# Triangular inverse by 32x32 substitution on VectorE, float32r expert queries, and a new order of the late modulation and the gates

### What does this kernel compute?

```python
# x (1, 1024, 1024); 4 delta heads of 128; chunks of 64; 8 expert heads, 128 keys, top 16
mod = silu(c) @ ada_w + ada_b               # shift1, scale1, gate1, shift2, scale2, gate2
h = rms_norm(x, norm1_gain) * (1 + scale1) + shift1
dn_qkv, dn_a, dn_b, dn_z, sw_q, sw_k, sw_v, g_dn, g_sw = split(h @ w_in)
dn_qkv = silu(causal_depthwise_conv(dn_qkv, conv_w))
# gated delta rule, per chunk and head
lower = where(strict, (kb @ k.T) * gam, 0)
t_inv = triangular_solve(eye + lower, eye)  # unit lower triangular inverse
u = t_inv @ (v * beta); w = t_inv @ (kb * exp(g))
# scan over chunks: v_new = u - w S; o = q S + a v_new; S = S exp(gl) + k_dec v_new
merged = sigmoid(g_dn) * y_dn + sigmoid(g_sw) * y_sw
x = x + gate1 * (merged @ w_out)
h2 = rms_norm(x, norm2_gain) * (1 + scale2) + shift2
q = h2 @ w_q                                # 1024 -> 8 heads x 2 x 128
s = q . sub_keys; top 16 of each half, top 16 of the 256 sums
out = sum(softmax(cv) * gelu(u_emb[e] . h2) * v_emb[e])
x = x + gate2 * out; return rms_norm(x, final_gain)
```

### Which lines change?

The inverse is computed another way. All eight tiles' `L` are made first, during the own projections. Their 128 diagonal blocks of 32x32 go through scratch memory so that each lies in one partition, VectorE inverts all of them by substitution, and the results go back through memory into `X` and `XT`. Two merges (32 to 64, 64 to 128) on TensorE remain. The expert queries become three float32r products of 256 columns with the tokens as weights, and are then transposed. The late modulation is loaded in pairs of 512 KB from the key and value products on, and its dot products stand between the convolutions, the masks and the merges. The branch gates use other PSUM banks, and the order of the projections, convolutions and copies changes.

```diff
+BLOCK = 32
+BLOCKS = P // BLOCK
+MERGES = 2
+LATE_SLAB = [0, 1, 2, 0, 1, 2] + [1, 2] * 5
+CONV_ORDER = [(0, 0), (0, 1), (0, 2), (0, 3), (0, 4), (1, 0), (0, 5), (1, 1), (0, 6), (1, 2), (0, 7), (1, 3), (1, 4), (1, 5), (1, 6), (1, 7)]
...
+            def late_pair(p):
+                if late_before(p) is not None:
+                    sp.wait_ge(ada_dot, ADA_EARLY + 2 * late_before(p) + 2)
+                for b in range(2):
+                    sp.dma_start(lateada[LATE_SLAB[p]][b], late_row(ada[:, ADA_EARLY + 2 * p + b])).then_inc(w_in[LATE_SLAB[p]], 16)
...
+            sp.wait_ge(L_done, TILES)
+            for b in range(BLOCKS):
+                sp.dma_start(d_blocks[:, b].rearrange("a i j -> i a j"),
+                             diagonal(L_all, b)).then_inc(solve_moved, 16)
+            sp.wait_ge(solve_moved, 64)
+            sp.dma_start(blocks[:].rearrange("p i j -> p (i j)"), d_blocks.rearrange("a b i j -> (a b) (i j)")).then_inc(solve_moved, 16)
             sp.wait_ge(own_mm, 4)
             own(6, wg[2], 22, 4)
+            late_pair(6)
+            sp.wait_ge(own_mm, 6)
             own(7, wg[3], 26, 4)
...
+            late_pair(7)
+            late_pair(8)
+            sp.wait_ge(solve_done, 1)
+            sp.dma_start(d_solveT.rearrange("a b i j -> (a b) (i j)"), solveT[:].rearrange("p i j -> p (i j)")).then_inc(solve_moved, 16)
+            sp.dma_start(d_solve.rearrange("a b i j -> (a b) (i j)"), solve[:].rearrange("p i j -> p (i j)")).then_inc(solve_moved, 16)
+            sp.wait_ge(zeros, 3)
+            sp.wait_ge(solve_moved, 112)
+            for d_x, x, x_in_place in ((d_solveT, XT_all, invT_in), (d_solve, X_all, inv_in)):
+                for b in range(BLOCKS):
+                    sp.dma_start(diagonal(x, b), d_x[:, b].rearrange("a i j -> i a j")).then_inc(x_in_place, 16)
+            late_pair(9)
...
             for tiles in BATCHES:
...
-                for s in range(1, LEVELS):
-                    for w, t in enumerate(tiles):
-                        pe.wait_ge(low_ready, low_count(t, s))
-                        if s == 1:
-                            pe.wait_ge(x0_done, t + 1)
-                        else:
-                            pe.wait_ge(lv_x, level_count(t, s - 1))
-                            each_head(2 * w + 1, lambda h, o: pe.transpose(o, XT[w][:, h], ident))
-                        each_head(2 * w, lambda h, o: mul(o, low[s % 2][w][:, h], XT[w][:, h])).then_inc(lv_s, 1)
-                    for w, t in enumerate(tiles):
-                        pe.wait_ge(lv_t1, level_count(t, s))
-                        each_head(2 * w + 1, lambda h, o: mul(o, X[w][:, h], t1[w][:, h])).then_inc(lv_p, 1)
-                    for f in between[tiles[0]].get(s, ()):
-                        f()
...
+                pe.wait_ge(invT_in, 64)
                 for w, t in enumerate(tiles):
+                    each_head(2 * w, lambda h, o: mul(o, L[t][:, h], XT[t][:, h])).then_inc(lv_s, 1)
+                fill[0]()
+                pe.wait_ge(inv_in, 64)
...
+                    pe.wait_ge(lv_t1, merge_count(t, 1))
+                    each_head(2 * w + 1, lambda h, o: mul(o, X[t][:, h], t1[w][:, h])).then_inc(lv_p, 1)
+                fill[1]()
+                for w, t in enumerate(tiles):
+                    pe.wait_ge(lv_x, merge_count(t, 1))
+                    each_head(2 * w + 1, lambda h, o: pe.transpose(o, XT[t][:, h], ident))
+                    each_head(2 * w, lambda h, o: mul(o, L[t][:, h], XT[t][:, h])).then_inc(lv_s, 1)
+                fill[2]()
...
-            def queries(b, ks):
+            def queries(i, b):
+                k = WQ_ORDER[i]
+                low = wq_low[k // 4][:, k % 4, b * HALF:(b + 1) * HALF].rearrange("p (a n) -> p a n", a=2)
+                return exact3(ps[:, 4 + b, :].rearrange("p (a n) -> p a n", a=2), h2hi[:, k], h2lo[:, k], wq_piece(i, b), low,
+                              i == 0, i == DC - 1)
...
-                    for k in ks:
-                        mm = pe.matmul(ps[:, 4 + b, j * P:(j + 1) * P], wq[k // 4][:, k % 4, n * P:(n + 1) * P], h2T[:, k],
-                                       start=(k == 4 and j == 0), stop=(k == 3 and j == 3))
+            def turn_queries(b):
+                pe.wait_ge(q_copied, b + 1)
                 for j in range(4):
+                    mm = pe.transpose(ps[:, 4 + b, j * P:(j + 1) * P], qrow[:, b % 2, j * P:(j + 1) * P], ident)
+                mm.then_inc(qt_mm, 1)
...
+            def query_weights_high(i):
+                k = WQ_ORDER[i]
+                act.wait_ge(x_in[k // 4], 32)
+                if i >= WQ_SLOTS:
+                    act.wait_ge(q_mm, i - WQ_SLOTS + 1)
+                elif i >= 3:
+                    act.wait_ge(wo_mm, 2)
+                else:
+                    act.wait_ge(mg_done, 2)
+                act.activation(wq_high(i), wq_like(i, wq[k // 4][:, k % 4]), ACT.Copy).then_inc(w_hi, 1)
...
-            act.wait_ge(q_mm, 1)
+            act.wait_ge(q_mm, 4)
             for n in range(HIGHS):
                 high(n)
...
+            def solve_blocks():
+
+                me.wait()
+                dve.wait_ge(solve_moved, 80)
+                for j in range(BLOCK - 1):
+                    r, shape = BLOCK - 1 - j, [P, BLOCK - 1 - j, j + 1]
+                    o = outer[:, 0:r * (j + 1)].rearrange("p (i c) -> p i c", c=j + 1)
+                    rest = solve[:, j + 1:BLOCK, 0:j + 1]
+                    me.mark(dve.tensor_tensor(o, blocks[:, j + 1:BLOCK, j:j + 1].to_broadcast(shape), solve[:, j:j + 1, 0:j + 1].to_broadcast(shape), ALU.mult))
+                    me.wait()
+                    me.mark(dve.tensor_tensor(rest, rest, o, ALU.subtract))
+                    me.wait()
+                dve.tensor_copy(solveT[:], solve[:].rearrange("p i j -> p j i")).then_inc(solve_done, 1)
...
+            late_ada(2)
+            solve_blocks()
+            late_ada(3)
+            dve.wait_ge(solve_moved, 112)
+            swa_mask(0)
+            swa_mask(1)
+            swa_max()
...
+            def query_weights_low(i):
+                k = WQ_ORDER[i]
+                dve.wait_ge(w_hi, DC + 1 + i + 1)
+                dve.tensor_tensor(wq_like(i, wq_low[k // 4][:, k % 4]), wq_like(i, wq[k // 4][:, k % 4]), wq_high(i).bitcast(F32),
+                                  ALU.subtract).then_inc(w_lo, 1)
```

More of the change, by code:

```diff
@@ L83, in batch_of, with merge_count, late_before, late_loads @@
             return b[0], len(b), b.index(t)
-def level_count(t, s):
+def merge_count(t, s):
     first, n, w = batch_of(t)
[L89 to L95, removed]
+    return MERGES * first + (s - 1) * n + w + 1
+def late_before(p):
+    return max((i for i in range(p) if LATE_SLAB[i] == LATE_SLAB[p]), default=None)
+def late_loads(p):
+    return 1 + 2 * LATE_SLAB[:p + 1].count(LATE_SLAB[p])
 def before(t):
@@ L165, in block_kernel, with late_row @@
         silcb = at("silcb", [P, D], O + 192.125)
-        lateada = [XH[:, 2 * b:2 * b + 2, 256:768] for b in range(3)]
+        lateada = [[XH[:, 4 * b:4 * b + 4, 256 * i:256 * i + 256] for b in range(2)] for i in range(3)]
+        def late_row(x):
+            return x.rearrange("p (a n) -> p a n", a=4)
         wsw = at("wsw", [P, 2, DC, P], O + 64)
@@ L190, in head @@
             return x[:, h // 2, h % 2, :]
[L193 to L206, removed]
+        L_all = at("L_all", [P, TILES * H, P], O + 144)
+        L = [L_all[:, H * t:H * t + H] for t in range(TILES)]
+        gm = L
+        XT_all = at("XT_all", [P, TILES * H, P], O + 32)
+        X_all = at("X_all", [P, TILES * H, P], O + 72)
@@ new lines, in block_kernel @@
+        XT = [XT_all[:, H * t:H * t + H] for t in range(TILES)]
+        X = [X_all[:, H * t:H * t + H] for t in range(TILES)]
+        solve = at("solve", [P, BLOCK, BLOCK], O + 64)
+        blocks = at("blocks", [P, BLOCK, BLOCK], O + 68)
+        solveT = at("solveT", [P, BLOCK, BLOCK], O + 68)
+        outer = masks[:, 3 * P:5 * P]
+        d_blocks, d_solve, d_solveT = [nc.dram_tensor(f"scratch_{n}", [TILES * H, BLOCKS, BLOCK, BLOCK], F32, kind="Internal").ap()
+                                       for n in ("blocks", "solve", "solveT")]
@@ new lines, in diagonal, with work, kept @@
+        def diagonal(x, b):
+            r = slice(BLOCK * b, BLOCK * (b + 1))
+            return x[r, :, r]
+        def work(name, kb):
+            return [at(f"{name}{w}", [P, H, P], O + kb + 2 * w) for w in range(3)]
+        vb, kbe, t1 = [work(n, kb) for n, kb in (("vb", 48), ("kbe", 54), ("t1", 96))]
+        def kept(name, kb):
+            return [at(f"{name}{t}", [P, H, P], O + kb + 2 * t) for t in range(TILES)]
+        wT, ktok, u = [kept(n, kb) for n, kb in (("wT", 112), ("ktok", 128), ("u", 144))]
@@ new lines, in _ @@
+            sp.wait_ge(zeros, 3)
[4 more added lines that the diff above has]
+            late_pair(9)
+            sp.wait_ge(own_mm, 10)
+            sp.dma_start(ogain, a["p_ogain"]).then_inc(late_in, 16)
```

(171 more changed lines are left out.)

608 lines of the change are left out of this document (314 added, 294 removed).

### What does the profiler show before the change?

How to read it: one execution, slowest core, us unless ns; L and a number is a source line. 1 busy time by engine, 2 the same in 40 slices (tenths; PEclk the granted TensorE clock), 3 DMA queues, 4 the chain that set the end, 5 groups by cost and what they waited for, 6 DMA issues and landing times.

```text
span 996.6 us, 11596 instructions; the slowest of 8 cores (976.5 to 996.6 us)
## 1 busy us (share of the span) xinstructions
PE 887.2 (89%) x4401; PEld 680.1 (68%) x4401; DVE 669.2 (67%) x1088; ACT 493.3 (49%) x769; POOL 136.9 (14%) x96
## 2 busy tenths in 40 slices
PE   6098999999898989987989999988899997888995
PEld 2086788647797979735966666655588886765764
DVE  2897693106956963321199773799998995777786
ACT  3144201673554433223244454555587884666675
POOL 0170000019719637000000000000000000000000
PEclk9599999899999989997898888999988999899998
DMA  8930147401352645099289999755589999999991
GB/s 266 323 126 1 43 168 256 166 4 64 89 186 65 178 118 169 7 320 338 99 256 293 264 270 264 214 170 169 172 274 335 327 326 269 313 315 308 315 322 58
DMA packets 44523, 204.80 MB, mean 205 GB/s; under 512 B 3250, under 2 KB 7986, under 8 KB 26932
## 3 DMA queue, kind: packets, MB, share of 16 engines
q1 hardware_dynamic: 44468, 204.07, 65.9%
HBM read 203.53 MB, written 0.52 MB: 205 GB/s over the span
## 4 chain that ended last, share of the span: by engine, by line
PE 56%; DVE 19%; DMA 17%; ACT 5%; issue 1%; POOL 1%; SPq 0%; DVEq 0%; ACTq 0%
DMA raw<-in_v 12%; PE ps L665 10%; PE ps L565 8%; PE ps L566 8%; PE ps L567 8%; PE ps L931 6%; PE ps L671 4%; PE ps L877 3%; DMA ada<-in_adaT 3%; DVE low_part L1587 3%; DVE hot L1693 2%; PE ps L946 2%; PE ps L863 2%; DMA XH<-in_adaT 1%; DVE XH L1299 1%
## 5 line engine op out<-in xcount | busy, mean ns | idle before, releaser
L1587 DVE TENSOR_TENSOR low_part<-raw,high_part 128x1024 fp32r<-128x1024 f32 x212 | 251.6, 1221 | 91.9 <-ACT high_part L1225 90.8
L1225 ACT ACTIVATE high_part<-raw 128x1024 fp32r<-128x1024 f32 x212 | 217.2, 1060 | 84.9 <-DMA raw<-in_v 53.9
L565 PE MATMUL ps<-high_part,wthl 128*128 128x512 f32 x256 | 104.9, 410 | 19.6 <-DVE low_part L1587 19.1
L566 PE MATMUL ps<-low_part,wthl 128*128 128x512 f32 x256 | 101.9, 398 | 0.0
L567 PE MATMUL ps<-high_part,wthl 128*128 128x512 f32 x256 | 101.7, 397 | 0.0
L931 PE MATMUL ps<-raw,h2T 128*128 128x512 f32 x176 | 92.6, 653 | 0.0
L565 PE MATMUL ps<-high_part,h2hi 128*128 128x512 f32 x168 | 80.2, 477 | 3.0 <-DVE low_part L1587 3.0
L565 PEld LDWEIGHTS ps<-high_part,wthl 128*128 128x128 f32 x256 | 49.2, 192 | 41.3 <-DVE low_part L1587 19.7
L565 PE MATMUL ps<-hhi,whi 128*128 128x512 f32 x128 | 51.9, 406 | 26.0 <-DVE hlo L1327 26.0
L1232 ACT ACTIVATE actg<-ps 128x512 f32<-128x512 f32 x32 | 36.8, 1148 | 70.2 <-PE ps L931 59.8
L567 PE MATMUL ps<-high_part,h2lo 128*128 128x512 f32 x168 | 70.1, 417 | 0.0
(11 more groups left out here) (310 smaller groups left out, 1608.2 us busy)
## 6 DMA issues: line engine op xcount, KB each, us to landing
raw<-in_u SPq DMA_DIRECT2D x64, 1024.0 KB, 6.4
raw<-in_v SPq DMA_DIRECT2D x64, 1024.0 KB, 26.3
XH<-in_adaT SPq DMA_DIRECT2D x32, 512.0 KB, 5.2
wg<-in_w_own SPq DMA_DIRECT2D x4, 2048.0 KB, 10.6
wq<-in_w_q SPq DMA_DIRECT2D x2, 4096.0 KB, 35.7
ada<-in_adaT SPq DMA_DIRECT2D x3, 2048.0 KB, 22.2
XH<-in_xT SPq DMA_DIRECT2D x2, 2048.0 KB, 14.1
wraw<-in_w_kv SPq DMA_DIRECT2D x4, 1024.0 KB, 17.4
```

What stands on the lines that cost most here:

```text
L565: pe.matmul(o, wh, xh, start=start, stop=False)
L566: pe.matmul(o, wh, xl, start=False, stop=False)
L1225: act.activation(high_of(n).rearrange("p a n -> p (a n)"), raw_of(n).rearrange("p a n -> p (a n)"), ACT.Copy).then_inc(part_high, 1)
L1587: dve.tensor_tensor(low_of(i), raw_of(i), high_of(i).bitcast(F32), ALU.subtract).then_inc(low_dve, 1)
```

### How long did it take before?

| what | before |
|---|---|
| time, median of 3 | 993.49 us |
| time of the profiled execution | 998.21 us |
| its span, slowest core (all: 976.5 to 996.6) | 996.6 us |
| TensorE matmul busy | 887.2 us (89%) |
| VectorE busy | 669.2 us (67%) |
| ScalarE busy | 493.3 us (49%) |
| GpSimd busy | 136.9 us (14%) |
| moved by DMA | 204.80 MB, 205 GB/s |
| chain that ended last | TensorE 56%, VectorE 19%, DMA 17%, ScalarE 5% |

### What happened to the run time?

New time over old: 0.9136, so faster.

The kernel takes 907.88 us (median of four) against 993.71 us before; the ratio is 0.9136, 95% interval 0.9078 to 0.9195. That is 86 us less. The profiled execution takes 909.22 us with a span of 907.4 us.

What follows compares the result with a forecast made beforehand. The prediction took TensorE to set the inversion stage, busy 44.9 of 50 us there. From 993.5 us it took 55 us for the inversion and 5 us for the expert queries, giving 933 us, range 900 to 965 us.

Steps and rivals of the forecast that it cites:

- The mechanism: Triangular inversion: TensorE sets this stage, so moving most levels to VectorE through memory removes 672 records; net about 55 us gained.
- this term: Inversion on TensorE: the 672 records that go last about 0.112 us each, so 75 us leave the engine.
- the net of the inversion: Inversion stage: 75 us leave TensorE, about 20 us of its idle time stays, net gain about 55 us.
- The exposed time of the round trip: Blocks through memory and VectorE: gates' products, attention and queries cover most; about 20 us of TensorE idle time stays.
- the way out: Lower blocks written to memory in 4,096 pieces of 128 bytes and read back: estimated 20 us.
- the substitution: Solve of the blocks on VectorE, 62 operations at about 0.43 us in 31 dependent pairs: estimated 27 us.
- the way back: Solved blocks scattered back in 8,192 pieces: estimated 30 us.
- The late modulation costs nothing on the path: Late modulation: it moves into idle DMA time and adds nothing on the path.
- The expert queries: Expert queries as float32r products: 21 to 25 us instead of 33.6, about half given back, 5 us gained.
- Kept to the end: Final stretch with value loads and full queues: as long as before, only starts earlier, so the gain is kept.
- The rival: Round trip: each of 12,288 pieces costs 0.236 us of queue time, 181 us in all, time about 1030 us; slower 0.08.

### Why was the prediction right, and where its steps missed?

It forecast 933 us with a range of 900 to 965, and 907.88 us was measured: inside the range, 25 us below the likeliest value. The mechanism was right, two terms were mis-sized, and they missed in opposite directions.

**Main cause.** The inversion by six levels of doubling kept TensorE busy; with two merges, 672 of 960 matmul records are gone. With as many records put back by repeating the products and transposes of the merges, the kernel took 944.6 us. Its yardstick, the changed kernel with float32 expert queries, took 879.2 us in the same job, and the kernel before 966.2 us. That is 65 of 87 us. The prediction had 75 us for this term, at 0.112 us a record; the row it names, 395 records in 44.91 us, gives 0.114 us and 76 us. The records' pace was about right: TensorE was busy 0.106 us for each record put back. But 7.1 us of them stood where it had waited.

**The step that failed: the net of the inversion, 75 - 20 = 55 us.** The traces show 88 us: 92.3 us less between the start of the own projections and that of the up-projection, and 4.2 us more ahead of them. Most of the error is in the 20 us. The sum added idle time of TensorE for the round trip of the blocks and took none away for the levels. But TensorE had been idle 16.6 us in that stretch before, nearly all of it waiting for results of the levels, and was idle 11.0 us after. That is 5.6 us less in place of 20 more, 25.6 of the 33 us that the term was short. The rest is busy time: 86.5 us less in the stretch, less the 4.2 us that were added ahead of it, in place of 75.

By experiment, 22 us of the 87 do not come back with the records. About 8 of them belong to the late modulation, by the point on it below; the other 14 were not isolated, and they are a net figure in which the exposed part of the round trip is already paid. Fewer waits in the chain of levels is what the traces offer for them; that is argued and not shown.

**The exposed time of the round trip, 20 us, was about half that.** TensorE waited 2.6 to 5.2 us for it on the eight cores of the first trace, and 5.5 to 8.6 us in the changed kernel's second. The price of the exposure was found by changing the substitution alone: without it 11.6 us came back of the 23 that it lasts, and with its operations doubled the kernel took 23.5 us more. So in this kernel the projections cover about half of the substitution, and from there on every microsecond of it is one of the kernel. In duration the forecast was too long: the way out at 20 us took 10.4 (5.3 into memory, the rest back to VectorE), the substitution at 27 us took 23.4, and the way back at 30 us took at most 17 (store issued at 229.3, first merge product at 246.7 us, for which TensorE did not wait).

What is exposed comes from the late modulation in the DMA queue. In the changed kernel the store of the result was issued 4.4 us after the result was written, and VectorE could go on 9.3 us after that. With the late modulation's loads and dot products taken behind the projections, and the substitution whole, the store went out at once and it took 4.0 us; TensorE did not wait for the stored result on any core, and the first merge product started 75.0 us after the own projections: the same as with the substitution left out, against 84.2 us in the changed kernel. A kernel that keeps the early late loads and only issues the store ahead of them was not run.

**"The late modulation costs nothing on the path" was wrong, both ways.** In the kernel before, its loads waited for the last own projection and its dot products stood among the levels. Put back to that place, they cost 8.1 us (887.3 against the 879.2 us of the yardstick), with 17.6 us of VectorE waiting for these loads where the changed kernel waits 2.2. So spreading them is a condition of the full gain. But in their new place they hold up the store of the substitution, by the point above: the 8.1 us are the net of some 10 us saved up to the first merge product and more than that lost in the merges.

**The expert queries, 5 us, were worth nothing.** From the first query product to the first expert product it took 36.2 us before and 33.1 after, and in the experiments 32.6 us with float32 queries and 29.3 with float32r. But from the output projection to the first float32 expert product the changed kernel needs 73.9 us on its slowest core, and the one with float32 queries 73.8. VectorE sets the pace there. The fifth low part of the expert tables starts 58.7 us after the output projection, and 58.6 us with float32 queries, and TensorE waits 6.1 us for low parts instead of 4.5. Two of these waits in the first trace of the changed kernel (start, length, what ran, idle before):

```profile
419.76 0.50 PE L632 MATMUL ps<-high_part,h2hi 128*128 128x512 f32 x1 [0.96 <-DVE low_part L1792]
422.99 0.50 PE L632 MATMUL ps<-high_part,h2hi 128*128 128x512 f32 x1 [1.56 <-DVE low_part L1792]
```

**Kept to the end: right.** From the first float32 expert product to the end it took 477.9 us before and 476.4 after, so the end moved by what the up-projection had moved.

**The rival did not come about.** It priced each of the 12,288 small pieces of the round trip like an average packet, 181 us in all, some 60 us of them for the way out. The 4,096 pieces of 128 bytes on the way out were in memory 5.3 us after their first issue: an average over packets of 4.6 KB said nothing about the small ones.

### What carries over to other kernels?

When a dependent chain of small products sits on the busiest engine, price its removal by the records that go, and then count the idle time between them, which goes too; here the records gave three quarters. When the work moves to another engine with a round trip through memory, it is free only as long as independent work of the first engine covers it: halve or double the moved part and see which part shows. And read the DMA queue in its order of issue: a load that waits for a later computation holds back every transfer behind it, and can turn a round trip that would be covered into one that shows.

### What did the runs show of the hardware?

- Scattered pieces of 128 bytes are cheap in this pattern: each transfer of 1,024 of them landed 3.4 us (into memory) and 3.6 to 4.2 us (back into SBUF) after its issue, while the plain 512 KB stores of the same data took 7.2 and 7.7 us with late loads ahead of them in the queue. With no late loads ahead, VectorE could go on 4.0 us after the first of the two stores was issued.
- The substitution is 62 dependent VectorE operations with a wait behind each; the largest, of 128x256, last 0.43 us and start 0.46 us apart, and all 62 take 23.4 us. The Trainium skill, "VectorE: DVE Perf Modes", section "The DRAIN you can't avoid", reports for tensor copies that a semaphore after each costs nothing beyond the flush of the pipeline that follows each anyway. The 0.03 us between the end of one operation and the start of the next agrees with it; no run here leaves a wait out.
- One late dot product of 128x1024 takes 1.22 us, but the second and third behind the substitution take 2.06 and 2.05 us, beside the first key scales of GpSimd (from 225.1 us on), which take 1.85 to 2.02 us instead of 1.04. Both are back at their pace when the other is idle. With the busy time of GpSimd down from 136.9 to 66.2 us, the 32 dot products average 1.30 us instead of 1.56.
- The clock dips behind a wait: from 191 to 250 us its mean is 0.91 with the wait of 8.6 us, and the eight gate products right behind the wait take 4.8 us; with the substitution left out it is 1.00, the level of 2.4 GHz, from 191 to 235 us, and they take 3.6 us. The first measurement and the later runs differ too, likely as two chips do, which is not shown: in the first the float32 expert products have a median of 696 ns in the kernel before and 592 ns after, with a mean granted clock of 0.93, and in the later ones 592 ns and 0.97. The kernel before takes 993.7 and 971.1 us, and the ratio of the change is the same, 0.914 and 0.911.
